# Two narrow projections: the high and low parts of the weights side by side in one stationary operand

## What was changed

The high and low weights of a narrow projection are stored side by side for each slice of channels, [hi | lo], in one tile. One matmul with both as its stationary operand (32 or 128 columns) and the high tokens streaming gives hi·hi in the lower half of the output's partitions and lo·hi in the upper half; a second matmul, with the high weights alone, adds hi·lo to the lower half. So each slice takes two matmuls, not three. The two halves are added later: for the gates by the following matmul, whose other operand (`g_alpha`) is loaded twice, one copy under the other; for the rotary key on VectorE, after a transpose of 128 instead of 64 partitions, by two further operations. The copies that make high and low weights now write blocks of 16 or 64 columns with gaps between them.

```diff
-        narrow_hi = sb("narrow_hi", [P, KT * ROPE], F32R)
-        narrow_lo = sb("narrow_lo", [P, KT * ROPE], F32R)
+        narrow_w = sb("narrow_w", [P, KT * 2 * ROPE], F32R)
...
-            sp.dma_start(g_alpha, gla_alpha_up[0]).then_inc(alpha_landed, 16)
+            for half_ in range(2):
+                sp.dma_start(g_alpha[GR * half_:GR * half_ + GR, :], gla_alpha_up[0]).then_inc(alpha_landed, 16)
...
-                a.activation(kr_hi, kr_raw, ACT.Copy).then_inc(krw_ready, 1)
+                a.activation(kr_w[:, :, 0, :], kr_raw.rearrange("p (k n) -> p k n", k=KT), ACT.Copy).then_inc(krw_ready, 1)
...
-                v.tensor_tensor(kr_lo, kr_raw, kr_hi.bitcast(F32), ALU.subtract).then_inc(krw_ready, 1)
+                v.tensor_tensor(kr_w[:, :, 1, :], kr_raw.rearrange("p (k n) -> p k n", k=KT), kr_w[:, :, 0, :].bitcast(F32),
+                                ALU.subtract).then_inc(krw_ready, 1)
...
-                a.activation(kr_t, ps[0:ROPE, 7, 0:T * P], ACT.Copy).then_inc(kr_out, 1)
+                a.activation(kr_t, ps[:, 7, 0:T * P], ACT.Copy).then_inc(kr_out, 1)
...
                 for t in range(T):
-                    v.tensor_scalar(kr_tok[:, t, :], ps[:, 7, 256 + ROPE * t:256 + ROPE * t + ROPE], rstd[:, 2 + t:3 + t],
+                    v.tensor_scalar(kr_tok[:, t, :], ps[:, 7, 256 + P * t + ROPE:256 + P * t + P], rstd[:, 2 + t:3 + t],
                                     None, ALU.mult).then_inc(kr_evac, 1)
+                for t in range(T):
+                    dve.wait_ge(kr_evac, 2 + t)
+                    v.scalar_tensor_tensor(out=kr_tok[:, t, :], in0=ps[:, 7, 256 + P * t:256 + P * t + ROPE],
+                                           scalar=rstd[:, 2 + t:3 + t], in1=kr_tok[:, t, :], op0=ALU.mult, op1=ALU.add).then_inc(kr_evac, 1)
...
-            def narrow(out_, hi, lo, n, ks):
+            def narrow(out_, w, n, ks):
 
                 for k in ks:
-                    w = slice(n * k, n * k + n)
-                    m.matmul(out_, hi[:, w], a_hi[:, k, :], start=k == 0, stop=False)
-                    m.matmul(out_, lo[:, w], a_hi[:, k, :], start=False, stop=False)
-                    ins = m.matmul(out_, hi[:, w], a_lo[:, k, :], start=False, stop=k == KT - 1)
+                    m.matmul(out_[0:2 * n, :], w[:, k, :, :].rearrange("p a n -> p (a n)"), a_hi[:, k, :], start=k == 0, stop=False,
+                             skip_group_check=True)
+                    ins = m.matmul(out_[0:n, :], w[:, k, 0, :], a_lo[:, k, :], start=False, stop=k == KT - 1,
+                                   skip_group_check=True)
                 return ins
...
-                        ins = m.transpose(ps[:, 7, 256 + ROPE * t:256 + ROPE * t + ROPE], kr_t[:, P * t:P * t + P], ident[0:ROPE, 0:ROPE])
+                        ins = m.transpose(ps[:, 7, 256 + P * t:256 + P * t + P], kr_t[:, P * t:P * t + P], ident[:, :])
```

More of the change, by code:

```diff
@@ L143, in build @@
         kr_raw = even[:, 5120:6144]
-        kr_hi, kr_lo = narrow_hi[:, :], narrow_lo[:, :]
+        kr_w = narrow_w[:, :].rearrange("p (k a n) -> p k a n", k=KT, a=2)
         lat = even[:, 0:2048].rearrange("p (t n) -> p t n", t=T)
@@ L160, in build @@
         ga_raw = work[:, 3072:3072 + KT * GR]
-        ga_hi, ga_lo = narrow_hi[:, 0:KT * GR], narrow_lo[:, 0:KT * GR]
+        ga_w = narrow_w[:, 0:KT * 2 * GR].rearrange("p (k a n) -> p k a n", k=KT, a=2)
         g_b = work[:, 2048:3072]
@@ L166, in build @@
         g_bias = work[:, 4096:4608]
-        g_alpha = work[0:GR, 4608:5120]
+        g_alpha = work[0:2 * GR, 4608:5120]
         att_junk = work[:, 2048:2304]
@@ L175, in build @@
         rope_m2 = work[:, 3328:3584]
-        kr_t = work[0:ROPE, 3584:3840]
+        kr_t = work[:, 3584:3840]
         kr_tok = work[:, 3840:3968].rearrange("p (t n) -> p t n", t=T)
@@ L197, in build @@
         rstd = sb("rstd", [P, 24])
-        ga_t = work[0:GR, 2048:2048 + T * P]
+        ga_t = work[0:2 * GR, 2048:2048 + T * P]
         idle = sb("idle", [P, 2])
@@ L485, in _ @@
             pool.wait_ge(krz_clear, 1)
-            pool.wait_ge(kr_evac, 2)
+            pool.wait_ge(kr_evac, 4)
             end = rotate(kr_tok, *mm[0], [kr_two[:, :, h, :] for h in range(2)], kr_roped)
@@ L568, in _ @@
                     act.wait_ge(ga_landed, 16)
-                    a.activation(ga_hi, ga_raw, ACT.Copy).then_inc(ga_ready, 1)
+                    a.activation(ga_w[:, :, 0, :], ga_raw.rearrange("p (k n) -> p k n", k=KT), ACT.Copy).then_inc(ga_ready, 1)
                 if s == 2:
@@ L837, in _ @@
                     dve.wait_ge(ga_ready, 1)
-                    v.tensor_tensor(ga_lo, ga_raw, ga_hi.bitcast(F32), ALU.subtract).then_inc(ga_ready, 1)
+                    v.tensor_tensor(ga_w[:, :, 1, :], ga_raw.rearrange("p (k n) -> p k n", k=KT), ga_w[:, :, 0, :].bitcast(F32),
+                                    ALU.subtract).then_inc(ga_ready, 1)
                 if s == 2:
@@ L881, in gates_taken @@
                 dve.wait_ge(gat_done, 1)
-                v.tensor_copy(ga_t, ps[0:GR, 6, 0:T * P]).then_inc(gat_ready, 1)
+                v.tensor_copy(ga_t, ps[0:2 * GR, 6, 0:T * P]).then_inc(gat_ready, 1)
             def gates_biased():
@@ L1176, in gates_down @@
                 ks = range(PK * j, PK * j + PK)
-                return narrow(ps[0:GR, 6, 0:T * P], ga_hi, ga_lo, GR, ks)
+                return narrow(ps[:, 6, 0:T * P], ga_w, GR, ks)
             def first_chunk(j):
@@ L1201, in gates_up @@
                 pe.wait_ge(gat_ready, 1)
-                pe.wait_ge(alpha_landed, 16)
+                pe.wait_ge(alpha_landed, 32)
                 for t in range(T):
@@ L1374, in rotary_keys @@
                     pe.wait_ge(krw_ready, 2)
-                    narrow(ps[0:ROPE, 7, 0:T * P], kr_hi, kr_lo, ROPE, range(KT)).then_inc(kr_done, 1)
+                    narrow(ps[:, 7, 0:T * P], kr_w, ROPE, range(KT)).then_inc(kr_done, 1)
             def rotary_keys_back(j):
```

## The computation

```python
D_MODEL, SEQ, GLA_GATE_RANK, MLA_ROPE_DIM = 2048, 256, 16, 64

def even_layer(...):
    h = rmsnorm(x, norm_g)
    ... ga = the last 16 columns of h @ w_in
    log_f = jax.nn.log_sigmoid((ga @ alpha_up + alpha_bias).astype(jnp.float32)) / GLA_GATE_NORM
    ...

def odd_layer(...):
    h = rmsnorm(x, norm_g)
    q_lat, kv_lat, k_rope, gate = jnp.split(h @ w_in, _split_points(ODD_SIZES), axis=-1)   # k_rope: 64 columns
    ...
    k_rope = apply_rope(k_rope, cos, sin)
    o = mla_attention(q_nope, q_rope, k_nope, k_rope, v)
```

## The kernel as it stood

| | |
|---|---|
| median of 3 runs | 841.35 us (841.31 to 842.04) |
| the profiled execution | 841.62 us, span 839.8 us |
| granted TensorE clock, mean | 0.996 |
| PE busy | 815.3 us (97%), 4025 matmuls |
| PEld busy | 688.4 us (82%) |
| DVE, ACT, POOL busy | 445.8 us (53%), 405.7 us (48%), 121.1 us (14%) |
| chain that ended last | PE 92%, DVE 3%, ACT 1%, issue 1%, DMA 1%, POOL 1% |

### Profiler output for the unedited kernel

The page is one execution under the profiler, slowest core; times in us unless marked ns, Lnnn a source line. Parts: engine busy times, 40 slices in busy tenths (PEclk is TensorE's granted clock), DMA queues, the critical chain, the costliest instruction groups (busy, mean ns, idle before and its releaser), DMA issues.

```text
span 839.8 us, 11569 instructions
## 1 busy us (share of the span) xinstructions
PE 815.3 (97%) x4025; PEld 688.4 (82%) x4025; DVE 445.8 (53%) x589; ACT 405.7 (48%) x573; POOL 121.1 (14%) x244
## 2 busy tenths in 40 slices
PE   5999999999999999999999999999999999999994
PEld 4878888888888888887888888888888998888883
DVE  3565666565444454546445544344545655664552
ACT  4664344445444554564445635344554454554451
POOL 5400221200001010030000100020013113100230
PEclk9999999999999999999999999999999999999998
DMA  8855564656665656543567566566534245355502
GB/s 271 306 151 155 152 175 131 179 163 167 184 181 170 177 159 189 175 151 115 189 198 204 172 198 178 152 196 171 167 116 128 93 131 201 104 173 175 197 29 100
DMA packets 76649, 139.04 MB, mean 166 GB/s; under 512 B 8840, under 2 KB 13104, under 8 KB 76480
## 3 DMA queue, kind: packets, MB, share of 16 engines
q1 hardware_dynamic: 76320, 137.96, 54.5%
q10 hardware_dynamic: 288, 0.52, 0.2%
HBM read 136.37 MB, written 2.10 MB: 165 GB/s over the span
## 4 chain that ended last, share of the span: by engine, by line
PE 92%; DVE 3%; ACT 1%; issue 1%; DMA 1%; POOL 1%; ACTq 0%; SPq 0%; POOLq 0%; DVEq 0%
PE ps L1114 27%; PE ps L1116 27%; PE ps L1115 26%; PE ps L1239 1%; PE ps L1135 1%; PE ps L1460 1%; PE ps L1461 1%; PE ps L1196 1%; PE ps L1417 1%; DMA raw<-in_w_in_even 1%; DVE w_lo L1031 1%; PE ps L1426 0%; PE ps L1435 0%; PE ps L1165 0%; PE ps L1164 0%
## 5 line engine op out<-in xcount | busy, mean ns | idle before, releaser
L797 DVE TENSOR_TENSOR w_lo<-raw,w_hi 128x1024 fp32r<-128x1024 f32 (+1 forms) x224 | 281.0, 1255 | 298.6 <-ACT w_hi L520 293.3
L1114 PE MATMUL ps<-w_hi,a_hi 128*128 128x512 f32 (+1 forms) x1024 | 401.6, 392 | 3.9 <-DVE a_lo L822 3.4
L1116 PE MATMUL ps<-w_hi,a_lo 128*128 128x512 f32 (+1 forms) x1024 | 396.6, 387 | 0.0
L1115 PE MATMUL ps<-w_lo,a_hi 128*128 128x512 f32 (+1 forms) x1024 | 396.2, 387 | 0.0
L520 ACT ACTIVATE w_hi<-raw 128x1024 fp32r<-128x1024 f32 (+1 forms) x220 | 232.5, 1057 | 301.1 <-PE ps L1116 300.3
L1114 PEld LDWEIGHTS ps<-w_hi,a_hi 128*128 128x128 f32 x1024 | 192.9, 188 | 41.7 <-DVE a_lo L822 3.6
L1116 PEld LDWEIGHTS ps<-w_hi,a_lo 128*128 128x128 f32 x1024 | 192.8, 188 | 38.2
L1115 PEld LDWEIGHTS ps<-w_lo,a_hi 128*128 128x128 f32 x1024 | 193.0, 188 | 36.2
L1031 DVE TENSOR_TENSOR w_lo<-raw,w_hi 128x1024 fp32r<-128x1024 f32 (+1 forms) x32 | 34.8, 1104 | 21.1 <-ACT w_hi L736 20.9
L473 POOL TENSOR_TENSOR work<-even,cos_ 128x128 f32<-128x128 f32 x16 | 11.8, 739 | 146.4 <-DVE even L809 146.4
L452 POOL TENSOR_TENSOR xs<-xs,work 128x512 f32<-128x512 f32 x7 | 12.9, 1837 | 132.7 <-ACT work L532 132.7
(11 more groups left out here) (188 smaller groups left out, 595.0 us busy)
## 6 DMA issues: line engine op xcount, KB each, us to landing
raw<-in_w_in_even SPq DMA_DIRECT2D x112, 512.0 KB, 3.7
raw<-in_w_in_odd SPq DMA_DIRECT2D x48, 512.0 KB, 3.6
raw<-in_w_out_even SPq DMA_DIRECT2D x32, 512.0 KB, 3.7
raw<-in_w_out_odd SPq DMA_DIRECT2D x32, 512.0 KB, 3.9
raw<-in_w_kv_up SPq DMA_DIRECT2D x16, 512.0 KB, 3.7
raw<-in_w_q_up SPq DMA_DIRECT2D x16, 384.0 KB, 3.3
xs<-in_x SPq DMA_DIRECT2D x6, 256.0 KB, 6.6
even<-in_final_norm SPq DMA_DIRECT2D x1, 1024.0 KB, 6.7
```

The costliest lines, as they stand in the source:

```text
L797: v.tensor_tensor(w_lo[:, s % RING, 0:w], raw[:, s % RAW, 0:w], w_hi[:, s % RING, 0:w].bitcast(F32), ALU.subtract).then_inc(lo_ready, 1)
L1114: m.matmul(acc, a_hi[:, k, tok], hi, start=first, stop=False)
L1115: m.matmul(acc, a_hi[:, k, tok], lo, start=False, stop=False)
L1116: ins = m.matmul(acc, a_lo[:, k, tok], hi, start=False, stop=last)
```

## Measured

Run time stayed within half a per cent, down by 0.42%.

The changed kernel takes 838.01 us (median of 7 runs, 837.48 to 839.05) against 841.83 us for the kernel before (7 runs, 841.22 to 842.19): 3.8 us less by the medians, ratio 0.9958 with a 95% interval of 0.9948 to 0.9968, which is 2.7 to 4.4 us.

The account below looks back on a forecast made before the run. The prediction took TensorE, 97% busy and 92% of the chain, to bound the kernel: 841.35 us - 3.7 us (1.82 rotary key, 1.87 gates) + 0.1 us for wider transposes = 837.75 us, given as 837.8 us, range 836.9 to 839.5.

Parts of the forecast that it names:

- TensorE bounds the kernel at both places: Rotary key and gates: TensorE is the bound, so 32 matmuls taken out shorten the run by their steps, 3.7 us.
- The step from start to start: Price of each narrow matmul taken out: 0.1135 us at the rotary key, 0.117 us at the gates.
- 1.82 us for the rotary key: Rotary key's projection: 16 of 48 matmuls go, at 0.1135 us each, saving 1.82 us.
- 1.87 us for the gates: Gates' projection: 16 of 48 matmuls go, at 0.117 us each, saving 1.87 us.
- A stationary operand of 128 instead of 64 columns stays hidden: 16 matmuls with wider operands: a 0.10 us load stays below the narrow step, so it adds nothing.
- The wider transposes cost 0.1 us: The rotary key's two transposes become wider and give back some 0.1 us in all.
- The work put on VectorE, ScalarE and the DMA queue stays off the path: Two VectorE operations, copies with gaps, second gate matrix load: on half-idle engines, results wanted a chunk later, adding nothing.
- The way to the slower side: The 64 narrow matmuls left take 0.23 us each, adding about 7.4 us: 845.1 us; chance of slower 0.02.

## Review

### Why the prediction was right

The forecast was 837.8 us, within 836.9 to 839.5, and faster; 838.01 us was measured. As a difference it was 3.6 us, and 3.8 us was measured by the medians, 3.7 us by the two traces. The main cause is that TensorE, the engine that bounds the kernel, has 32 matmuls fewer: by the traces 1.71 us at the gates and 1.71 us at the rotary key, and 0.25 us from the transposes that became wider. One term of the forecast's sum had the wrong sign, and two were a little too large.

**TensorE bounds the kernel at both places, so each matmul taken out is worth its step: right, and this is the main cause.** With one third matmul per slice put back, 32 in all, and everything else of the change kept, the kernel took 841.21 us, 0.3 us less than the 841.51 us of the kernel before in the same runs (ratio 0.9995, 0.9986 to 1.0004). So the gain shrinks from 3.8 to 0.3 us by these matmuls alone. Against the trace of the changed kernel 1.80 us come back at the rotary key and 1.77 us at the gates, 0.1 us of the latter by a later start of some transposes. The reading behind the forecast was that TensorE is 97% busy, is 92% of the chain and waits for nobody near the narrow matmuls.

**The step from start to start, not the duration, gives the price: right.** The trace of the kernel before lists a narrow matmul with 0.28 us, but the next one starts 0.1135 to 0.117 us later. Thirty-two durations would have been 9 us. The forecast was 1.82 us for the rotary key and 1.87 us for the gates; the traces show 1.71 us for each. At the gates the pieces themselves are 1.85 us shorter, as forecast, and some 0.1 us is lost again among the wide matmuls behind them; why is not shown. With the gates alone in two passes the kernel took 839.93 us, 1.6 us below the kernel before in the same runs, so each of the two projections gives its part.

**A stationary operand of 128 instead of 64 columns stays hidden behind 256 streaming tokens: nearly right.** The step rose from 0.1135 to 0.1169 us, which is 0.1 us in 32 matmuls and the reason why the rotary key gave 1.71 and not 1.82 us. With 128 columns in both passes it rose to 0.1200 us and the kernel took 837.85 us: the load has a small price, which the median of the kernel does not show. The Trainium skill, "TensorE: Matmul & The Clock Gate", section "LDWEIGHTS (loading the stationary operand)", has the time of a load grow with its columns and not with its rows, P / 1.2 ns for P columns, by which 64 more columns are an estimated 53 ns. The traces of before and after agree on the growth: for the rotary key a load of 128*64 lasts up to 134 ns and one of 128*128 up to 189 ns. They don't agree on the level, which by the formula would be 53 and 107 ns; the measurement decides. In these lines the three figures are the shortest, the median and the longest load; the longest are the rotary key's, before and then after.

```profile
L1163 PEld LDWEIGHTS ps<-a_hi,narrow_hi x32: 93/116/134, 17.1 to 525.0; 128*16 128x16 f32 x16, 128*64 128x64 f32 x16
```

```profile
L1168 PEld LDWEIGHTS ps<-a_hi,narrow_w x32: 107/148/189, 17.1 to 521.6; 128*32 128x32 f32 x16, 128*128 128x128 f32 x16
```

The traces agree on the rows too: the loads of the rotary key's transposes last 138 ns with 64 rows and with 128. Of the 55 ns that a wide load lasts longer, 6 to 7 ns reach the step.

**The wider transposes cost 0.1 us: wrong, they save 0.25 us.** This term had the wrong sign. It took the time of a transpose from full 128-row ones that run in a row, and set it against no figure for the 64-row transposes that they replace. These had a stall: their weight load came 0.32 us after the start of the matmul ahead, with the load unit idle for 0.35 us, and the passage took 0.93 us. With 128 rows it takes 0.68 to 0.69 us, in all three kernels that have them; in the two that have 64 rows it takes 0.93 us. Together the three errors, 0.1 us too much at the rotary key, 0.16 us too much at the gates and 0.35 us too little here, nearly cancel. That the total was nearer than its parts is luck.

**The work put on VectorE, ScalarE and the DMA queue stays off the path: right.** For the rotary key the copy of the high weights into blocks with gaps takes 1043 ns for 1044 before, the subtraction for the low ones 1218 ns for 1220. VectorE's two further operations come to 0.57 us (285 ns each) in an engine that is 53% busy, and their result is waited for by GpSimd, not by TensorE. The second load of the gate's matrix delayed nothing: the first wide matmul starts at 10.97 us for 10.96, and the matmuls that use the matrix wait for no transfer before or after.

**The way to the slower side, a switch between operands of unequal width that brings each narrow matmul to the 0.23 us of a wide one, did not come.** The step with alternating widths (0.1169 us) lies between those of equal ones (0.1135 and 0.1200 us).

### What to carry to other kernels

Where a product is made of several passes over the same streaming operand and the stationary one has columns to spare, put the parts side by side and add the halves later, in a matmul that is due anyway or in a cheap operation of an engine with time to spare; the gain is the number of passes saved times the step from start to start, if TensorE has no waits there. Take a price from starts, never from durations of a pipelined engine, and look up the row of the old form as well as of the new: here the transposes with fewer rows were not the cheaper ones.

### What the runs showed of the hardware that was not expected

**The transposes with 64 rows were dearer than those with 128, because their weight load came late.** Two transposes with 64-row loads cost 0.25 us more than two with 128-row loads at the same place (0.93 against 0.68 us, in two and in three kernels). The weight load of the 64-row form began only when the matmul ahead was well under way, with 0.35 us of idle time put down to issue. The four matmuls that take the gate's rank up again show such idle time too, 0.8 us in three places, with 16 rows before and with 32 after. But it is not shown that the rows decide: the 64-row transposes also stream 64 columns and not 128, and a few loads with 128 rows elsewhere have such idle time (1.0 us in three places among 48 transposes). What in the chip holds these loads back was not tried.

**The time at which TensorE's steps halve varies, and the start of the kernel moves with it by 1.1 us.** The timeline of TensorE in the kernel with the third pass put back, and then in the changed kernel:

```profile
10.95 0.79 PE L1120 MATMUL ps<-w_hi,a_hi 128*128 128x512 f32 x1 [3.37 <-DVE a_lo L822]
...
13.68 0.52 PE L1120 MATMUL ps<-w_hi,a_hi 128*128 128x512 f32 x1
14.04 0.40 PE L1121 MATMUL ps<-w_lo,a_hi 128*128 128x512 f32 x1
14.27 0.40 PE L1122 MATMUL ps<-w_hi,a_lo 128*128 128x512 f32 x1
...
15.98 0.36 PE L1168 MATMUL ps<-a_hi,narrow_w 128*32 128x256 f32 x1
```

```profile
10.97 0.80 PE L1120 MATMUL ps<-w_hi,a_hi 128*128 128x512 f32 x1 [3.02 <-DVE a_lo L822]
...
13.70 0.63 PE L1120 MATMUL ps<-w_hi,a_hi 128*128 128x512 f32 x1
14.13 0.63 PE L1121 MATMUL ps<-w_lo,a_hi 128*128 128x512 f32 x1
...
17.12 0.36 PE L1168 MATMUL ps<-a_hi,narrow_w 128*32 128x256 f32 x1
```

Both start their wide matmuls at the same time, after a wait of some 3 us. In the first the step falls from 0.43 us (512 columns at the 1.2 GHz level) to 0.23 us (about the 2.4 GHz level) at the seventh matmul, in the second not before the transposes that follow the twelfth (so too in the kernel before, and with both passes wide); the granted clock of these stretches reads 1.00 in both, so the steps have to be read. The first narrow matmul comes at 15.98 or 17.12 us almost for that reason alone, so two single executions can differ by over a quarter of this change's effect. The Trainium skill, "TensorE: Matmul & The Clock Gate", section "What's actually happening", says that the point of transition isn't tied to the start of the kernel and varies; these traces agree. What an early rise gives isn't always kept: in the kernel with the gates alone in two passes it came early too (first narrow matmul at 16.09 us), and the next transposes then waited for VectorE, with 0.96 us from the wide matmul ahead to the first of them, for 0.23 us elsewhere.

```profile
19.18 0.39 PE L1118 MATMUL ps<-w_hi,a_lo 128*128 128x512 f32 x1
20.14 1.06 PE L1137 MATMUL ps<-ident,xs 128*128 128x128 f32 x8 [0.57 <-DVE a_lo L822]
```
